# Expert products of a decoder layer: three split products, or one fp32 product by column groups of the array

### Which function is being tuned?

```python
D_MODEL, D_EXPERT, N_EXPERTS, TOP_K = 1024, 512, 32, 2
...
    def expert_block(args):
        xb, e = args
        return (jax.nn.silu(xb @ w_eg[e]) * (xb @ w_eu[e])) @ w_ed[e]
...
    y_rows = yb[dest] * gate_s[:, None].astype(yb.dtype)
    out = jnp.zeros((N, D_MODEL), yb.dtype).at[tok_s].add(y_rows)
...
    return layer_norm(DN_ALPHA * h + hierarchical_moe(h, ...), ln2_g, ln2_b)
```

### What was edited?

- Gate, up and down products are single fp32 products; the parts, the casts and the subtractions of the weights are gone.
- The 96 rows of a block are two parts, of 64 and of 32 rows. A product of 64 rows writes one half of the array's columns, and two of them, with different weight columns, stand side by side; a product of 32 rows writes a quarter, and four stand side by side. The hidden rows come out in the same manner, and the router's gate weights are brought to this layout by 60 small products in place of 10.
- The gate weight of a token is multiplied into the hidden rows, no longer into the result.
- The weights have nine places, of three experts. Gate and up columns are laid out beforehand in two blocks of 2 MB per expert. SyncE's and ScalarE's queues each load one block and half of the down weights.
- At the start only expert 1's gate and up weights are asked for ahead of the first gather's end; the down weights and expert 2's follow it.
- The products for the further blocks' lists are made only where there are such blocks.

The diff, cut: of what was there before, which stands above, little is repeated.

```diff
-SLOTS = 2
-CHUNK = 2048
+SLOTS = 3
+BIG, REST = 64, 32
+GROUPS = P // REST
+LOOP = range(3, 27)
+SLOT_USES = [len(range(s, NE, 3)) for s in range(3)]
...
-        raw, low_part = places(ea, eb), places(ea_split, eb_split)
-        high_part = {"g": z_split[:, 4096:8192], "d": z_split[:, 0:4096], "u": z_split[:, 8192:12288]}
-        GU_PLACE, DN_PLACE = {"g": (0, 3), "u": (2, 5)}, (4, 1)
+        gu_place = [[eb[:, 8192:12288], ea[:, 8192:12288]], [ea[:, 0:4096], ea[:, 4096:8192]], [eb[:, 0:4096], eb[:, 4096:8192]]]
+        dn_place = [z2[:, 4096:8192], z2[:, 8192:12288], z2[:, 0:4096]]
...
+            def load_gates(e, s, c):
+                sp_e.dma_start(gu_place[s][c], gu_d[bass.ds(2 * e + c, 1)].rearrange("o p x -> p (o x)")).then_inc(gu_loaded[s][c], 16)
+            def load_down(e, s):
+                sp_e.dma_start(dn_place[s][:, 0:2048], dn_d[bass.ds(e, 1), 0].rearrange("o p x -> p (o x)")).then_inc(dn_loaded[s], 16)
+            load_gates(0, 0, 0)
...
+            for s in range(2):
+                sp_e.wait_ge(krow_stored[s], 16 * 3)
+            load_gates(1, 1, 0)
+            sp_e.wait_ge(gathered[0], 16)
+            load_down(0, 0)
+            load_gates(2, 2, 0)
+            load_down(1, 1)
+            load_down(2, 2)
+            def following(e, s):
+                sp_e.wait_ge(rest_ps, e + 1)
+                load_gates(e + 3, s, 0)
+                sp_e.wait_ge(dn_big_ps, e)
+                load_down(e + 2, (s + 2) % SLOTS)
+            sp_e.wait_ge(rest_ps, 1)
+            load_gates(3, 0, 0)
...
-            for i in range(NK):
-                n = TILES[i % NTT][1]
-                last = pe.matmul(ps[0:BLK, 3, 0:NE], ohr_f[0:n, i, :], ohg[0:n, i // NTT, i % NTT, :], start=i == 0, stop=i == NK - 1)
+            for k, (first, rows, times) in enumerate(((0, BIG, 2), (BIG, REST, GROUPS))):
+                for i in range(NK):
+                    n = TILES[i % NTT][1]
+                    for j in range(times):
+                        last = pe.matmul(gates_at[j * rows:(j + 1) * rows, k, :], ohr_f[0:n, i, first:first + rows],
+                                         ohg[0:n, i // NTT, i % NTT, :], start=i == 0, stop=i == NK - 1)
...
+            def gate_up_big(e, s, weights, ready):
+                pe.wait_ge(xgt_sb, e + 1)
+                if not (isinstance(e, int) and e == 0):
+                    pe.wait_ge(big_hid, e)
                 for c in range(2):
+                    ready(c)
+                    w = weights[c].rearrange("p (k h n) -> p k h n", k=4, h=2)
+                    for k in range(4):
+                        for half in range(2):
+                            last = pe.matmul(ps[half * BIG:(half + 1) * BIG, 2, :], ecols[s][:, 4 * c + k, 0:BIG], w[:, k, half, :],
+                                             start=c + k == 0, stop=c + k == 4)
+                last.then_inc(big_ps, 1)
+            def gate_up_rest(e, s, weights):
+                if not (isinstance(e, int) and e == 0):
+                    pe.wait_ge(rest_hid, e)
+                for c in range(2):
+                    w = weights[c].rearrange("p (k h two n) -> p k h two n", k=4, h=2, two=2)
+                    for k in range(4):
+                        for j in range(GROUPS):
+                            n0 = (j % 2) * P
+                            last = pe.matmul(ps[j * REST:(j + 1) * REST, 3, 0:2 * P].rearrange("p (two n) -> p two n", two=2),
+                                             ecols[s][:, 4 * c + k, BIG:BLK], w[:, k, j // 2, :, n0:n0 + P], start=c + k == 0, stop=c + k == 4)
+                last.then_inc(rest_ps, 1)
 
             def turn_hidden(e):
+                pe.wait_ge(big_hid, e + 1)
+                for c in range(2):
+                    pe.transpose(hid_ps[:, c * P:(c + 1) * P], hid_big[:, c * P:(c + 1) * P], eye)
+                pe.wait_ge(rest_hid, e + 1)
+                pe.transpose(hid_ps[:, 2 * P:3 * P], hid_rest, eye).then_inc(hid_turned, 1)
+            def down(e, weights, ready):
+                w = weights.rearrange("p (k d) -> p k d", k=KF)
+                pe.wait_ge(hcols_sb, e + 1)
+                ready()
+                if not (isinstance(e, int) and e == 0):
+                    pe.wait_ge(yo_rest, e)
                 for k in range(KF):
+                    for j in range(GROUPS):
+                        last = pe.matmul(ps[j * REST:(j + 1) * REST, 6, 0:256], hcols_rest[:, k, :], w[:, k, j * 256:(j + 1) * 256],
+                                         start=k == 0, stop=k == KF - 1)
+                last.then_inc(dn_rest_ps, 1)
+                if not (isinstance(e, int) and e == 0):
+                    pe.wait_ge(yo_big, e)
+                for k in range(KF):
+                    for half in range(2):
+                        last = pe.matmul(ps[half * BIG:(half + 1) * BIG, 5, :], hcols_big[:, k % 2, k // 2, :], w[:, k, half * 512:(half + 1) * 512],
+                                         start=k == 0, stop=k == KF - 1)
+                last.then_inc(dn_big_ps, 1)
+            def gates_of(e, s, rounds):
+                gate_up_big(e, s, gu_place[s], lambda c: pe.wait_ge(gu_loaded[s][c], 16 * rounds))
+                gate_up_rest(e, s, gu_place[s])
+            def rows_of(e, s, rounds):
+                down(e, dn_place[s], lambda: pe.wait_ge(dn_loaded[s], 32 * rounds))
+            def expert(e, s, rounds):
+                before_s = (s + 2) % SLOTS
+                gates_of(e, s, rounds)
+                rows_of(e - 1, before_s, rounds - (s == 0))
+                columns(e + 2, before_s, rounds + (s > 0))
+                turn_hidden(e)
...
+            load_gates(1, 1)
...
+            ac.wait_ge(gathered[0], 16)
+            load_down(0, 0)
+            load_gates(2, 2)
+            load_down(1, 1)
+            load_down(2, 2)
...
+            def silu_big(e):
+                ac.wait_ge(big_ps, e + 1)
+                if not (isinstance(e, int) and e == 0):
+                    ac.wait_ge(big_hid, e)
+                ac.activation(act_big, ps[:, 2, 0:256], ACT.Silu).then_inc(big_act, 1)
+            def silu_rest(e):
+                ac.wait_ge(rest_ps, e + 1)
+                if not (isinstance(e, int) and e == 0):
+                    ac.wait_ge(rest_hid, e)
+                ac.activation(act_rest, ps[:, 3, 0:P], ACT.Silu).then_inc(rest_act, 1)
+            def rows_back(e, s, before):
+                ac.wait_ge(dn_big_ps, e + 1)
+                if before is not None:
+                    ac.wait_ge(scattered[s], 16 * before)
+                ac.copy(yo[s][0:BIG, 0:512], ps[0:BIG, 5, :])
+                ac.copy(yo[s][0:BIG, 512:1024], ps[BIG:P, 5, :]).then_inc(yo_big, 1)
+            def expert(e, s, before, load=(True, True)):
+                silu_big(e)
+                silu_rest(e)
+                if load[0]:
+                    load_gates(e + 3, s)
+                last_s = (s + 2) % SLOTS
+                rows_back(e - 1, last_s, before)
+                if load[1]:
+                    load_down(e + 2, last_s)
...
+            def columns_copy(e, s):
+                ve.wait_ge(xgt_ps, e + 1)
+                ve.tensor_copy(ecols[s], rows_ps).then_inc(xgt_sb, 1)
...
+            def multiply_big(e):
+                ve.wait_ge(big_act, e + 1)
+                if not (isinstance(e, int) and e == 0):
+                    ve.wait_ge(hid_turned, e)
+                ve.scalar_tensor_tensor(hid_big, ps[:, 2, 256:512], gate_big[:, column_of(e)], act_big, ALU.mult, ALU.mult).then_inc(big_hid, 1)
+            def multiply_rest(e):
+                ve.wait_ge(rest_act, e + 1)
+                ve.scalar_tensor_tensor(hid_rest, ps[:, 3, P:2 * P], gate_rest[:, column_of(e)], act_rest, ALU.mult, ALU.mult).then_inc(rest_hid, 1)
+            def rows_back(e, s, before):
+                ve.wait_ge(dn_rest_ps, e + 1)
+                if before is not None:
+                    ve.wait_ge(scattered[s], 16 * before)
+                for j in range(GROUPS):
+                    last = ve.tensor_copy(yo[s][BIG:BLK, j * 256:(j + 1) * 256], ps[j * REST:(j + 1) * REST, 6, 0:256])
+                last.then_inc(yo_rest, 1)
+            def hidden_copy(e):
+                ve.wait_ge(hid_turned, e + 1)
+                if not (isinstance(e, int) and e == 0):
+                    ve.wait_ge(dn_big_ps, e)
+                ve.tensor_copy(hcols, hid_ps).then_inc(hcols_sb, 1)
+            def expert(e, s, before, ahead=True):
+                last_s = (s + 2) % SLOTS
+                multiply_big(e)
+                multiply_rest(e)
+                rows_back(e - 1, last_s, before)
+                if ahead:
+                    columns_copy(e + 2, last_s)
+                hidden_copy(e)
...
```

More of the change, by code:

```diff
@@ L518, in _ @@
                     sp_e.wait_ge(x_split, XQ + 6)
-                    load_gu(0, "u", GU_PLACE["u"][0])
+                    load_gates(0, 0, 1)
             sp_e.wait_ge(y_ps, NTT + 1)
[L521 to L544, removed]
```

(176 more changed lines are left out.)

254 lines of the change are left out of this document (79 added, 175 removed).

### What does the profiler show before the change?

The page is one execution under the profiler, slowest core; times in us unless marked ns, Lnnn a source line. Parts: engine busy times, 40 slices in busy tenths (PEclk is TensorE's granted clock), DMA queues, the critical chain, the costliest instruction groups (busy, mean ns, idle before and its releaser), DMA issues.

```text
span 1140.7 us, 16730 instructions
## 1 busy us (share of the span) xinstructions
PE 1089.6 (96%) x6232; PEld 877.0 (77%) x6232; DVE 837.7 (73%) x974; ACT 608.7 (53%) x568; POOL 293.7 (26%) x197
## 2 busy tenths in 40 slices
PE   9999999999998899978999999999999999999990
PEld 8999998999996688855677777777777777777760
DVE  2799999700127564784999988888888888988865
ACT  3322211222136721123687777878778787787854
POOL 2453530223210041112124233232332313323110
PEclk9999999999998999987999999999999999999995
DMA  8468723246417302446899999999889899999924
GB/s 288 158 250 319 280 94 138 102 141 197 146 56 283 110 19 74 153 183 218 303 385 369 382 354 351 373 347 383 351 356 369 335 365 361 369 358 370 345 82 160
DMA packets 41059, 293.10 MB, mean 257 GB/s; under 512 B 11007, under 2 KB 14719, under 8 KB 25661
## 3 DMA queue, kind: packets, MB, share of 16 engines
q1 hardware_dynamic: 22573, 201.71, 45.0%
q10 hardware_dynamic: 7728, 64.88, 15.2%
q0 software_dynamic: 10720, 25.98, 8.0%
HBM read 286.83 MB, written 41.12 MB: 287 GB/s over the span
## 4 chain that ended last, share of the span: by engine, by line
PE 89%; DVE 4%; DMA 3%; ACT 2%; issue 1%; POOLq 0%; POOL 0%; SPq 0%; DVEq 0%; ACTq 0%
PE ps L996 10%; PE ps L998 10%; PE ps L997 10%; PE ps L1020 5%; PE ps L1022 5%; PE ps L1021 5%; PE ps L592 4%; PE ps L591 4%; PE ps L590 4%; PE ps L867 3%; PE ps L643 3%; PE ps L979 2%; PE ps L645 2%; PE ps L647 2%; PE ps L646 2%; PE ps L718 2%
## 5 line engine op out<-in xcount | busy, mean ns | idle before, releaser
L1792 DVE TENSOR_TENSOR region_b_split<-region_b,z_split 128x2048 fp32r<-128x2048 f32 x96 | 216.9, 2286 | 25.7 <-ACT z_split L1296 25.4
L1792 DVE TENSOR_TENSOR region_a_split<-region_a,z_split 128x2048 fp32r<-128x2048 f32 x96 | 216.7, 2286 | 22.9 <-ACT z_split L1296 22.7
L996 PE MATMUL ps<-z_split,scratch_split 128*96 128x512 f32 x512 | 205.9, 402 | 0.0
L998 PE MATMUL ps<-z_split,scratch_split 128*96 128x512 f32 x512 | 201.2, 393 | 0.0
L1296 ACT CAST z_split<-region_a 128x2048 fp32r<-128x2048 f32 x96 | 179.8, 1907 | 0.6
L1296 ACT CAST z_split<-region_b 128x2048 fp32r<-128x2048 f32 x94 | 176.1, 1908 | 2.6 <-PE ps L998 2.0
L1461 DVE SCALAR_TENSOR_TENSOR z_conv_gates<-scratch,column_vectors,z_conv_gates 128x512 f32<-128x512 f32 x240 | 142.9, 675 | 0.0
L592 PE MATMUL ps<-z_split,region_b_split 128*128 128x272 f32 x384 | 111.2, 290 | 0.0
L590 PE MATMUL ps<-z_split,region_b_split 128*128 128x272 f32 x384 | 110.8, 288 | 0.0
L998 PEld LDWEIGHTS ps<-z_split,scratch_split 128*96 128x96 f32 x512 | 82.8, 162 | 36.3
L591 PE MATMUL ps<-z_split,region_b_split 128*128 128x272 f32 x384 | 110.4, 288 | 0.0
(11 more groups left out here) (293 smaller groups left out, 2021.9 us busy)
## 6 DMA issues: line engine op xcount, KB each, us to landing
region_b<-in_w_expert_gate SPq DMA_DIRECT2D x16, 2048.0 KB, 12.2
region_a<-in_w_expert_gate SPq DMA_DIRECT2D x16, 2048.0 KB, 12.4
region_a<-in_w_expert_down SPq DMA_DIRECT2D x16, 2048.0 KB, 11.9
region_b<-in_w_expert_down SPq DMA_DIRECT2D x16, 2048.0 KB, 11.7
region_b<-in_w_expert_up ACTq DMA_DIRECT2D x15, 2048.0 KB, 12.6
region_a<-in_w_expert_up ACTq DMA_DIRECT2D x14, 2048.0 KB, 12.8
region_b<-in_w_in_pairs SPq DMA_DIRECT2D x20, 1024.0 KB, 4.9
region_b<-in_cache_tiles POOLq DMA_DIRECT2D x16, 768.0 KB, 4.8
```

Source lines behind the costliest of these rows:

```text
L996: pe.matmul(out, xh[:, k, :], hi[:, k, :], start=k == 0, stop=False)
L998: last = pe.matmul(out, xl[:, k, :], hi[:, k, :], start=False, stop=k == KD - 1)
L1792: ve.tensor_tensor(low_part[place][:, part], raw[place][:, part], high_part[high or w][:, part].bitcast(F32), ALU.subtract).then_inc(low_s ...
```

### How long did it take before?

| | |
|---|---|
| median time | 1143.42 us |
| time of the profiled execution | 1142.52 us |
| its span, first to last instruction | 1140.7 us |
| mean granted clock of TensorE | 0.973 |
| TensorE products (PE) busy | 1089.6 us, 96% |
| TensorE weight loads (PEld) busy | 877.0 us, 77% |
| VectorE (DVE) busy | 837.7 us, 73% |
| ScalarE (ACT) busy | 608.7 us, 53% |
| GpSimd (POOL) busy | 293.7 us, 26% |
| moved by DMA | 293.10 MB, mean 257 GB/s |
| TensorE's share of the chain that ended last | 89% |

### What was expected?

It took TensorE's products to set the experts' pace, with a DMA floor close by. 24 us from 32 experts and 2 us at the start, tail unchanged, took 1143.4 to 1117 us; range 1095 to 1146, 8 times in 10.

### What happened to the run time?

The edit saved 2.4% of the run time.

The changed kernel takes 1115.06 us in the median of 4 runs (1112.69 to 1120.03), against 1143.18 us before (4 runs): the ratio is 0.9761, with a 95% interval of 0.9739 to 0.9783. That is 28.1 us less.

What follows compares the result with a forecast made beforehand.

Steps and rivals of the forecast that it cites:

- the quarters and halves run side by side with little loss, 17.2 us per expert: Expert products on TensorE: 15.5 us at perfect overlap, small loss per instruction, plus turns of 0.86 and about 0.45 us.
- 24 us from the experts: Expert stage: 0.76 us less for each of 32 experts, 24 us in all.
- the start gives 2 us, as the first gather meets less weight traffic: Before the first expert: 11.3 us gather meets less weight traffic, but sixty gate products replace ten; 2 us gained.
- the DMA engines have a floor near 17.2 us per expert: Expert stage: moving 6.59 MB per expert takes at least 17.2 us at the higher rate, 384 GB/s.
- The strongest way to the other side: Expert products: only two quarters run together, quarters cost 10.3 us not 5.2, kernel near 1275 us; slower overall 0.20.
- the relief of VectorE and ScalarE: Expert stage: these engines lose their splits but were not last, so no gain was counted.

### Why was the prediction right?

**The main cause.** The 32 experts take 17.31 us each in place of 17.96. TensorE sets their pace before and after: from the first expert product to the last it is idle 1.9 us in all before and 0.7 us after. The gain does not come from less work on the array. Call one column at one cycle of the clock a column step. Before, an expert's products are 72 x 512 = 36,864 column steps. After, they are 12 times 512 and 12 times 256 columns, with four steps a column in fp32 and with the halves and quarters side by side: again 36,864, or 15.36 us at 2.4 GHz. An fp32 product of 272 columns took 0.4575 us in the kernel before, 4.04 steps a column. The Trainium skill, page "FP8 and Floating Point Precision", section "TensorE Precision Notes", has true fp32 as four passes through the array, and the trace agrees. Three quarters of the array's columns (96 of 128) times four passes is three passes. What shrinks is the time beyond the steps: a split product of 512 columns took 0.231 us (17.96 less 1.31 us of turns, over 72), 18 ns over its 0.213, and 72 of them lost 1.29 us per expert; the fp32 products in halves and quarters take 15.92 us and lose 0.56. That is 0.73 us less, of which 0.08 goes to the turns. That the other engines do not make the split product's loss was shown: with nearly all of the casts and subtractions cut from the kernel before, VectorE and ScalarE fell to 39 and 29% busy, and an expert still took 17.96 us (1139.3 us in all against 1141.1). Nor do the transfers or the width of the weights: ahead of the experts, with the DMA engines at rest and 32 columns of weights in place of 96, a split product of 512 columns also took 0.231 us. What inside the product costs the 18 ns stays open: one of 272 columns in the projections takes 126 ns (36 of them in 4.54 us), 13 ns over its 113, so it is neither a fixed price nor one per column alone.

**Where the 28 us lie.** In two traces of nearly equal mean granted clock, 0.973 before and 0.974 in a second set of runs of the changed kernel (median 1114.7 us), with spans of 1140.7 and 1113.3 us, the stage from the first expert product to the last one's end fell from 577.5 to 554.0 us (23.5; 32 times 0.65 is 20.8 of it, and of the other 2.7 us 1.2 are TensorE's idle time; where the rest lies stays open). The stretch from the end of the last list product to the first expert product fell from 17.2 to 13.9 us (3.3). The tail behind the last product is 30.9 and 30.6 us. These and 0.3 us ahead of the router's lists make the 27.4 us between the two spans.

**Step: the quarters and halves run side by side with little loss, 17.2 us per expert.** Right, 17.31. The products take 15.92 us (15.5 at perfect overlap, 15.9 in the forecast) and the turns 1.39 (1.31 forecast). That concurrency carries it was shown by turning only the order: with the four products of a quarter in a row the same products took 11.7 us in place of 5.3, and the kernel 1320.4 us. In the changed kernel a set of four products of 256 columns, one in each quarter, takes 0.435 us (3.48 us for eight sets), and one alone would take 0.43 us by the 1.68 ns a column of a whole fp32 product, an estimate. The Trainium skill, page "TensorEngine Tiling (Array Packing)", section "Key Properties", says that different tiles can load weights and multiply in parallel; the trace agrees.

**Step: 24 us from the experts.** 0.76 us for each was a little too much: 0.65 was measured, 20.8 us for 32. That the stage gave 23.5 us all the same is luck, as the prediction had no term for the 2.7 us at its edges.

**Step: the start gives 2 us, as the first gather meets less weight traffic.** It gave 3.3. With 4 MB of weights asked for ahead of the gather again, TensorE waited 3.2 us for it and the kernel took 3.7 us more, so the traffic is the reason. But the wait was only a part of the price. Behind it the granted clock was 0.50, and the eight filling products ahead of the first expert, whose results nothing reads, took 3.62 us in place of 1.89. In the kernel before they took 3.54 us behind a wait of 1.77 us. From the first of them to the first expert product it was 3.06 us there and 1.82 us after the change, so about 1.2 of the 3.3 us are this clock. The prediction had no such term. The sixty gate products cost little: 4.4 us against 3.8 us for ten.

**Step: the DMA engines have a floor near 17.2 us per expert.** Right in size. With most products of 32 rows left out, TensorE's work fell to 13.0 us per expert, but the stage took 17.1 us per expert and TensorE waited 82 us for weights. The DMA engines moved 385 GB/s from 560 to 1000 us, against 384 in the changed kernel, and the kernel took 1110.1 us, only 5 us less. Some 50 us of that run are products slowed by the clock behind the waits, so 17.1 us is the most that the floor can be.

**The strongest way to the other side** (only two quarters run together, an expert takes 22 us and the kernel near 1275 us) did not come about. Its price was sound: with each quarter's products in a row, where by the estimate 1.8 quarters are at work on the average, an expert took 23.7 us and the kernel 1320 us.

**What it put at nothing.** The prediction counted nothing for the relief of VectorE and ScalarE, as they were not last, and that held: they are busy 368 and 383 us less, and cutting their work from the kernel before left the pace of an expert as it was. It did not speak of the third set of weight places. With the loads asked for one expert later, as if there were only two sets, the kernel took 1116.2 us against 1114.7, with overlapping ranges.

### What carries over to other kernels?

Count the column steps of the array before hoping for fewer passes: 96 rows as 64 + 32 in column groups make four-pass fp32 exactly as many steps as a three-product split of all 96, and what remains is the loss at each product, 18 ns of 231 for the split ones here. Column groups overlap in full only when neighbours in the program lie in different groups, so loop over the groups innermost; the other order cost 205 us. And look at the next bound first: here the weights' transfers stood 0.2 us per expert below TensorE, so at this rate of transfer further work on its products brings about 6 us (32 times 0.2), and leaving most of the quarters out brought 5. A wait of TensorE should be counted with the slower products that come behind it: 3.2 us of waiting moved the first expert product by 4.9 us.

### What was not expected of the hardware?

- Products of one quarter in a row still overlap with the next quarter's: 48 of them took 11.7 us, not 20.7 us. In the timeline a record of the down products starts ahead of three records of gate and up that stand before it in the program.
- The form of the product has a loss of its own: 18 ns for each split product of 512 columns, with VectorE and ScalarE relieved or not, with the DMA engines 93% busy or at rest, and with 96 or 32 columns of weights; but 0.56 us for all 15.92 us of fp32 products in column groups, 0.18 of it in the 7.01 us of halves for gate and up.
- A wait of 3.2 us just ahead of the experts cost more than itself: the eight filling products behind it took 3.62 us in place of 1.89 us, and the first halves 4.03 us in place of 3.65. The granted clock from 530 to 532 us was 0.50 in that run, and 1.00 without the wait.
